# Loading an expert's three matrices as one 3 MB transfer, issued after the projection that frees the buffer

**Profiler page.** How to read it: one execution, slowest core, us unless ns; L and a number is a source line. 1 busy time by engine, 2 the same in 40 slices (tenths; PEclk the granted TensorE clock), 3 DMA queues, 4 the chain that set the end, 5 groups by cost and what they waited for, 6 DMA issues and landing times.

```text
span 1106.8 us, 10808 instructions
## 1 busy us (share of the span) xinstructions
PE 1001.9 (91%) x4164; PEld 563.2 (51%) x4164; DVE 387.9 (35%) x845; ACT 224.9 (20%) x444; POOL 166.6 (15%) x160
## 2 busy tenths in 40 slices
PE   2899999999899899999999999999957997878886
PEld 0455554655555557777777777745533332322222
DVE  3313332135755413233233333317672332221222
ACT  3212630114345411011011011102110220110111
POOL 0000000010430112132132232100010111101101
PEclk9999999999999989999999999999977998988898
DMA  9735345100000244113113113082169999999995
GB/s 372 295 105 211 152 152 193 64 5 2 1 1 1 96 178 150 52 48 105 48 48 105 47 48 105 13 361 102 54 241 386 370 383 404 402 418 403 403 409 153
DMA packets 36452, 196.12 MB, mean 177 GB/s; under 512 B 7537, under 2 KB 11313, under 8 KB 25905
## 3 DMA queue, kind: packets, MB, share of 16 engines
q1 hardware_dynamic: 31488, 184.40, 42.4%
q0 software_dynamic: 4768, 10.50, 3.9%
q10 hardware_dynamic: 144, 0.52, 0.1%
HBM read 188.13 MB, written 14.09 MB: 183 GB/s over the span
## 4 chain that ended last, share of the span: by engine, by line
PE 80%; DMA 10%; issue 4%; DVE 3%; ACT 1%; POOL 0%; SPq 0%; POOLq 0%; DVEq 0%; ACTq 0%
PE psum L968 22%; PE psum L1156 9%; PE psum L705 8%; PE psum L989 8%; PE psum L1027 5%; DMA r_bv<-in_w_e 4%; PE psum L1172 4%; PE psum L822 3%; PE psum L907 2%; DMA r_w<-in_w_ada 2%; PE psum L706 2%; PE psum L923 2%; PE psum L933 2%; PE psum L714 2%; DMA r_w<-h_scratch,tab 2%
## 5 line engine op out<-in xcount | busy, mean ns | idle before, releaser
L968 PE MATMUL psum<-r_h,r_w 128*128 128x320 f32 x512 | 143.6, 433 | 0.0
L2269 POOL TENSOR_TENSOR r_w<-r_w 128x512 f32<-128x512 f32 x64 | 80.7, 1272 | 307.2 <-PE psum L968 238.0
L968 PEld LDWEIGHTS psum<-r_h,r_w 128*128 128x128 f32 x512 | 97.1, 190 | 40.6 <-issue 0.3
L968 PE MATMUL psum<-r_ys,r_w 128*128 128x320 f32 x384 | 108.6, 432 | 0.0
L705 PE MATMUL psum<-r_h,r_w 128*128 128x512 f32 x192 | 100.1, 603 | 1.5 <-DVE r_h L1603 1.5
L968 PEld LDWEIGHTS psum<-r_ys,r_w 128*128 128x128 f32 x384 | 73.0, 190 | 30.4
L1430 ACT ACTIVATE r_bv<-r_bv 128x320 f32<-128x320 f32 x64 | 30.1, 470 | 272.8 <-DVE r_bv L1887 272.8
L1027 PE MATMUL psum<-r_w,r_bv 128*128 128x512 f32 x160 | 73.9, 608 | 0.0
L706 PEld LDWEIGHTS psum<-r_h,r_w 128*128 128x128 f32 x192 | 36.8, 191 | 46.6 <-issue 46.6
L2280 POOL DMA_INDIRECT out_y<-r_bv,tab x17 | 26.8, 1576 | 207.3 <-DVE r_bv L2120 187.3
L989 PE MATMUL psum<-r_ys,r_w 128*128 128x320 f32 x192 | 55.6, 432 | 0.0
(11 more groups left out here) (382 smaller groups left out, 1624.3 us busy)
## 6 DMA issues: line engine op xcount, KB each, us to landing
r_a<-in_w_ada SPq DMA_DIRECT2D x8, 2048.0 KB, 7.9
r_w<-in_w_gate SPq DMA_DIRECT2D x32, 512.0 KB, 4.5
r_a<-in_w_e SPq DMA_DIRECT2D x6, 2048.0 KB, 31.5
r_c<-in_w_e SPq DMA_DIRECT2D x5, 2048.0 KB, 32.1
r_c<-in_w_e SPq DMA_DIRECT2D x8, 1024.0 KB, 36.9
r_w<-in_w_e SPq DMA_DIRECT2D x4, 2048.0 KB, 35.0
r_ys<-in_w_e SPq DMA_DIRECT2D x4, 2048.0 KB, 36.1
r_bv<-in_w_e SPq DMA_DIRECT2D x4, 2048.0 KB, 38.2
```

The costliest lines, as they stand in the source:

```text
L968: ins = mm(gate_bank(u, n), w[:, k, :], x[:, k, :], start=(k == 0), stop=(k == HK - 1))
L2269: g.tensor_tensor(w_mix[n], x, y, op).then_inc(s_wm, 1)
```

**Old kernel.**

| what | value |
|---|---|
| time, median of 3 runs | 1110.74 us (1110.59 to 1111.04) |
| the profiled execution: time / span | 1108.71 / 1106.8 us |
| PE busy | 1001.9 us, 91% of the span |
| DVE / ACT / POOL busy | 35% / 20% / 15% |
| bytes moved | 196.12 MB, 177 GB/s on average |
| granted PE clock, mean | 0.964 of full |
| landing of a 2048 KB load in the idle queue early on (in_w_ada) | 7.9 us |
| landing of a 2048 KB expert load (in_w_e) | 31.5 to 38.2 us |

**Reference program.**

```python
a = jnp.einsum('td,edf->tef', t, p['w1'])          # w1, w3: 32 x 1024 x 256
u = jnp.einsum('td,edf->tef', t, p['w3'])
y = jnp.einsum('tef,efd->td', jax.nn.silu(a) * u * combine[:, :, None], p['w2'])   # w2: 32 x 256 x 1024
```

**Modification.** An expert that is not among the first six, not in the buffer with two places and not in the last unit is now loaded by one transfer of 6144 numbers per partition, instead of one of 4096 and one of 2048. It is issued where w2 was issued, after the wait on s_Y. It reports on the semaphore of w13, and PE no longer waits for a w2 of its own. The wait on s_A stays only where some expert of the list is still loaded in parts.

```diff
 W13_PIECES = [4 if 2 <= i < NBUF else 1 for i in range(len(STREAM))]
-W2_PIECES = [2 if 2 <= i < NBUF or i % NBUF == NBUF - 1 else 1 for i in range(len(STREAM))]
+WHOLE = [i >= NBUF and i % NBUF != NBUF - 1 and i not in AT[LAST] for i in range(len(STREAM))]
+W2_PIECES = [0 if WHOLE[i] else 2 if 2 <= i < NBUF or i % NBUF == NBUF - 1 else 1 for i in range(len(STREAM))]
...
+        whole = [x[:, 0:EW] for x in (r_a, r_c, r_w, r_ys, r_bv)]
...
-                if AFTER[u]:
+                if any(not WHOLE[i] for i in AFTER[u]):
                     sp.wait_ge(s_A, u + 1)
                 for i in AFTER[u]:
                     if i in AT[LAST]:
                         load_piece(i, wexp[i % NBUF][0][:, 0:W13 // 2], 0, W13 // 2, w13_loaded[i % NBUF])
-                    else:
+                    elif not WHOLE[i]:
                         load_w13(i)
...
                 if u and AFTER[u - 1]:
                     sp.wait_ge(s_Y, u)
                     for i in AFTER[u - 1]:
-                        load_w2(i)
+                        if WHOLE[i]:
+                            load_piece(i, whole[i % NBUF], 0, EW, w13_loaded[i % NBUF])
+                        else:
+                            load_w2(i)
```

**Effect.** Slower: a run takes 4.3% more time than it did.

The changed kernel takes 1158.28 us (median of 3 runs, 1155.26 to 1158.7) against 1110.74 us. The ratio is 1.0426 with a 95% interval of 1.0409 to 1.0443: 47.5 us slower. The forecast was slower, 1131 us, 1118 to 1146 us; the direction was right and the size was less than half of the real one. The profiled execution took 1158.28 us with a span of 1156.4 us; its mean granted PE clock is 0.944 instead of 0.964.

The account below looks back on a forecast made before the run. The prediction took the expert stream to be bound by the DMA engines and summed 11 us at the start, 4 us at later units and 5 us at the end to 20 us: 1131 us, range 1118 to 1146 us.

Parts of the forecast that it names:

- That the stage is bound by DMA and that a gap is not made good: Expert stream, 820 to 1084 us: DMA share about 1.0, PE needs less per pair; a DMA-bound stream gives no lost time back.
- The first gap: Start of the refills: first issue at 862.57 instead of 847.24 us, queue empty from about 852 to 864 us, 10 to 12 us lost.
- The later gaps: Later units: next issue and start of bytes take 15 to 17 us against 15.3 us queued; 0 to 2 us per unit, say 4.
- one pair, 6.3 MB or 15.3 us of transfers, is still queued: Later units: when a pair lands, one more pair is queued, 15.3 us at 411 GB/s, covering most of the wait for bytes.
- PE's slow clock as part of that path: PE's cycle per pair: 12.3 us at full clock, about 15 us when the first half falls to the slow clock.
- The end: End of the stream: the last whole expert queues behind the first matrices of the last two; 4 to 6 us lost.
- the term for the hidden product before the last: End of the stream: this product starts late, as its whole expert queues behind the last two's first matrices; 4 to 6 us.
- The strongest other side, a higher rate of longer transfers: Expert stream: 24 KB per partition raises 405 to 425 GB/s over 210 us, worth 10 us; time 1106 us; chance of faster 0.05.

**Why the prediction was right in kind and wrong in size.**

The change lets a refill of an expert buffer wait until the unit's projection is done, and lets PE wait for all 3 MB of an expert before its hidden product. The kernel became 47.5 us slower (ratio 1.0426; the two profiled executions are 49.6 us apart), and the profile places 45.8 us. The DMA engines, which bound this stage at 400 GB/s, stand empty for 26.2 us in four gaps. And 19.6 us more of PE's work lie behind the last byte, 39.4 instead of 19.8 us. Each of the two parts of the change was then tried by itself. With the issue times of before and only PE's wait for both transfers added, the stream had next to no gap (0.9 us) and the kernel lost 21.7 us, 18.7 of them behind the last byte. Late issue with the transfers and waits apart brought gaps of 14.5 us, and 15.2 us more behind the last byte, for the order of the last loads. So the first gap comes from late issue alone, two thirds of the later ones (10.5 of 15.6 us) need both parts of the change, and at the end either part costs most of what both cost together. With whole experts only in the first half it lost 19.6 us, nearly all of it as gaps (16.4 us), and the end stayed as it was.

- **That the stage is bound by DMA and that a gap is not made good: right.** The share of the DMA engines was about 1.0 from 844 to 1084 us before, and the gaps and the end add up to all but 1.6 us of what the profiled execution lost in this stage.
- **The first gap, forecast at 10 to 12 us: right.** The first refill is issued at 866 instead of 847 us, behind the projection, and the queue had run dry at 855 us. The gap is 10.6 us, and 9.1 to 10.4 us in the experiments that keep the late first refill.
- **The later gaps, forecast at 0 to 2 us for each unit and 4 us in all: too small, they are 15.6 us.** The step that failed is that one pair, 6.3 MB or 15.3 us of transfers, is still queued whenever a pair lands. Every sixth expert keeps its early issue, since its buffer lies in two places. Its 2.1 MB went out at 873 us, ahead of the pair issued at 884 us. PE starts on that pair at 913.07 us. Counted in issues, 4.2 MB are then still to come: 10.5 us at 401 GB/s. They last until about 922 us, but from 913.07 us on PE takes 10.1 us for the hidden product, 1.0 for the transpose and 3.6 for the projection, and the next issue comes at 927.83 us. At the other two gaps again 4.2 MB follow. Taking the early issue away from these experts too left 1.9 us of later gaps and made the kernel 9.4 us faster than the changed one. And with late issue but separate transfers and waits, where PE starts as soon as the first matrices are in, the later gaps were 5.1 us.
- **PE's slow clock as part of that path: right in kind.** PE waits for the pair from 900 us on; the granted clock is then 0.50 in the window from 908 us, the lower of its two levels (1.2 and 2.4 GHz), and the hidden product takes 10.1 us, where one without such a wait takes 7.5 us.
- **The end, forecast at 4 to 6 us: too small, it is 19.6 us.** The step that failed is the term for the hidden product before the last. It was worked out as a short delay, without following the order of the queue back from the last byte. Before, this product needed only first matrices, and 10.5 MB of other loads were issued behind the pieces it waits for; it started some 24 us ahead of the last byte. Now it waits for an expert that has only the last unit's second matrices, 2.1 MB, behind it, and starts 4 us ahead. The 43 us of work from that product to the end are the same in both kernels.
- **The strongest other side, a higher rate of longer transfers: it did not come.** The stream ran at 401 GB/s with 3 MB transfers and at 400 GB/s in the kernel before (by the time of the loads' own packets, between 895 and 1087 us, 420 and 422 GB/s), and cutting the 3 MB transfers in two gave nothing back (54.5 us above the kernel before). The Trainium skill, DMA: Bandwidth & Descriptors, section Bandwidth, has the rate rise with the size of a transfer, from 341 GB/s at 1 MB to 425 GB/s at 16 MB, issued by another engine. In this trace, with several transfers queued, going from 2 and 1 MB to 3 MB moved it by 1 GB/s.

The Trainium skill, Perfetto Trace Analysis, section Optimization Strategy, says that the same gap repeating on the engine that should be saturated can mean too little buffer space. The six buffers are the same in both kernels here, and the gaps appear in one of them: with these six, it is the time and the order of the refills, and what PE waits for, that made them. Whether more buffers would close them was not tried.

Open: the last 1.6 us between the two profiled executions, and why the streams of two of the experiments ran at 393 and 394 GB/s.

**What to carry to other kernels.**

When a stream of weights bounds a kernel, count at each landing what is still queued behind it, in the order of issue, and set it against the time until the next issue: one piece that overtakes leaves less behind the landing, and the queue runs dry before the next issue. Then walk back from the last byte: the work of the last units is hidden only as far as their parts land early, so the part that is needed first should be issued and waited for by itself there. Merging two loads into one makes the first part wait for the second, and its buffer for the last reader of both.

**What the runs showed of the hardware.**

One issue on the SyncE queue often takes 0.33 to 0.43 us, but not always: one of 1 MB held it for 8.02 us in the kernel before, at 1037.26 us and with no store ahead of it on this queue. Behind the two small stores of the slot table (7.5 KB each) the next 2 MB issue held the queue for 10.60 us in the changed kernel and 11.83 us in the one before, so in the changed kernel the two loads behind it went out at 884 us, although the projection that frees their buffers was over at 878 us. Whether the stores held it was not tried. In the kernel with late issue and separate transfers the first load behind the same stores took 0.33 us and the second 8.31 us.
